# Nine table loads gathered in the last three key steps, their exponentials in the last ten query steps

## The diff under test

GpSimd issues the nine pieces' loads three at a time in key steps 17, 18 and 19, in place of one in each of steps 10 to 18. ScalarE does its ten table steps (the exponential of the sinks, six of A, three of B) in query steps 6 to 15, in place of 1 to 10.

```diff
@@ ScalarE, query steps @@
             square(NE + tt)
             if 1 <= tt <= NE - KPOOL:
                 key_scale(KPOOL + tt - 1)
-            if 1 <= tt <= 10:
-                table_step(tt - 1)
+            if 6 <= tt <= 15:
+                table_step(tt - 6)
@@ GpSimd, key steps @@
-            if e >= 10:
+            if e >= 17:
                 POOL.wait_ge(s_red, e + 1)
-                load_tab(e - 10)
+                for k in range(3):
+                    load_tab(3 * (e - 17) + k)
```

## What the kernel has to compute

```python
p = jax.nn.softmax(s + bias[None], axis=-1)            # neighbourhood attention (A), bias from rpb
...
s = jnp.where(valid[None, :, None, None], s + bias[None, None], NEG_INF)   # sliding window (B), bias from t5_table
e = jnp.exp(s - m)
p = e / (jnp.sum(e, axis=-1, keepdims=True) + jnp.exp(sk - m))
```

## Baseline

| | us |
|---|---|
| device time, median of 3 (lowest, highest) | 952.55 (944.98, 954.39) |
| profiled execution, its device time | 946.25 |
| profiled execution, span of the slowest core | 945.2 |
| TensorE busy | 910.8 (96%) |
| VectorE busy | 398.3 (42%) |
| ScalarE busy | 320.2 (34%) |
| GpSimd busy | 255.1 (27%) |

### Profiler output for the unedited kernel

How to read it: one execution, slowest core, us unless ns; L and a number is a source line. 1 busy time by engine, 2 the same in 40 slices (tenths; PEclk the granted TensorE clock), 3 DMA queues, 4 the chain that set the end, 5 groups by cost and what they waited for, 6 DMA issues and landing times.

```text
span 945.2 us, 16316 instructions; the slowest of 8 cores (935.1 to 945.2 us)
## 1 busy us (share of the span) xinstructions
PE 910.8 (96%) x5507; PEld 445.7 (47%) x5610; DVE 398.3 (42%) x624; ACT 320.2 (34%) x530; POOL 255.1 (27%) x328
## 2 busy tenths in 40 slices
PE   5799999999999999999999999999999999999998
PEld 2455544455554444444444444444444444444444
DVE  2577657776665566777834211122111221121211
ACT  3454366478887884122332210011101111011100
POOL 5248969833322423644412300000000000000000
PEclk9899999999999999999999999999999999999999
DMA  8989976578647853999785952200031000310012
GB/s 188 240 185 187 143 150 105 94 160 185 163 107 147 188 138 97 196 230 302 217 191 120 184 103 89 89 1 1 1 111 68 1 1 17 118 45 1 0 45 90
DMA packets 77458, 110.98 MB, mean 117 GB/s; under 512 B 35265, under 2 KB 51393, under 8 KB 77122
## 3 DMA queue, kind: packets, MB, share of 16 engines
q1 hardware_dynamic: 63986, 73.10, 27.2%
q0 software_dynamic: 13392, 36.84, 24.1%
HBM read 107.84 MB, written 27.83 MB: 144 GB/s over the span
## 4 chain that ended last, share of the span: by engine, by line
PE 84%; DMA 8%; issue 3%; DVE 2%; ACT 2%; POOL 1%; DVEq 0%; ACTq 0%; POOLq 0%; SPq 0%
PE ps L572 32%; PE ps L684 15%; PE ps L348 13%; PE ps L462 9%; DMA xt<-xe 5%; PE ps L542 4%; PE ps L518 2%; PE ps L526 2%; DMA out<-xt 2%; PE ps L414 2%; PE ps L438 2%; DMA gts<-sg 1%; PE ps L674 1%; PE ps L479 1%; PE ps L495 1%
## 5 line engine op out<-in xcount | busy, mean ns | idle before, releaser
L572 PE MATMUL ps<-hT,WGU 128*128 128x512 bf16 x1378 | 303.8, 379 | 1.6
L572 PEld LDWEIGHTS ps<-hT,WGU 128*128 128x128 bf16 x1408 | 137.6, 98 | 165.2
L1047 ACT ACTIVATE sgb<-ps 128x512 f32<-128x512 f32 x88 | 52.5, 597 | 359.9 <-PE ps L572 359.9
L834 DVE TENSOR_TENSOR uT<-ps,sgb 128x512 bf16<-128x512 f32 x88 | 60.8, 691 | 248.1 <-ACT sgb L1047 248.1
L684 PE MATMUL ps<-WD,uT 128*128 128x512 bf16 x647 | 142.4, 379 | 0.7
L462 PE MATMUL ps<-hT,wgr 128*128 128x512 bf16 x477 | 119.4, 380 | 4.4 <-issue 2.4
L684 PEld LDWEIGHTS ps<-WD,uT 128*128 128x128 bf16 x660 | 64.6, 98 | 77.9
L1181 POOL TENSOR_SCALAR sg<-th 128x512 bf16<-128x512 f32 x64 | 41.7, 657 | 125.4 <-ACT th L996 68.9
L462 PEld LDWEIGHTS ps<-hT,wgr 128*128 128x128 bf16 x512 | 44.2, 98 | 56.3 <-issue 13.8
L919 DVE TENSOR_TENSOR x2t<-ps,x2t 128x1024 f32<-128x1024 f32 x15 | 18.4, 1225 | 123.5 <-PE ps L684 123.5
L542 PE MATMUL ps<-Wout,yT 128*128 128x512 bf16 x248 | 58.7, 379 | 1.4 <-DVE xt L818 1.1
(11 more groups left out here) (110 smaller groups left out, 975.8 us busy)
## 6 DMA issues: line engine op xcount, KB each, us to landing
xt<-xe SPq DMA_DIRECT2D x29, 512.0 KB, 8.2
WGU<-w_gu POOLq DMA_DIRECT2D x22, 512.0 KB, 8.7
gts<-sg SPq DMA_DIRECT2D x64, 128.0 KB, 3.8
gl<-gts SPq DMA_DIRECT2D x32, 256.0 KB, 7.5
out<-xt SPq DMA_DIRECT2D x16, 512.0 KB, 7.0
x2t<-out SPq DMA_DIRECT2D x16, 512.0 KB, 3.3
out<-x2t SPq DMA_DIRECT2D x15, 512.0 KB, 2.7
WD<-w_dn POOLq DMA_DIRECT2D x22, 256.0 KB, 20.9
```

What stands on the lines that cost most here:

```text
L572: ins = PE.matmul(bank(2 * s + half), lhsT=WGU[j][:, half, c, :], rhs=hT[:, c, u * 512:(u + 1) * 512], start=(c == 0), stop=(c == 7))
L834: DVE.tensor_tensor(out=uT[j][:], in0=bank(2 * s + 1), in1=sgb[s][:], op=ALU.mult).then_inc(s_u, 1)
L1047: ACT.activation(out=sgb[s][:], in_=bank(2 * s), func=AF.Silu).then_inc(s_silu, 1)
```

## Expected

TensorE was taken to bound the kernel throughout, 911 of 945 us. The terms, -0.5 us in the key steps and +0.3 us at the handover, summed to about nothing: 951.5 us, range 944.5 to 957.

## Timing with the edit

Change in run time: +0.53%.

| | before | changed |
|---|---|---|
| device time, median of 19 executions each, us | 950.25 | 955.18 |
| lowest, us | 944.98 | 951.48 |
| profiled execution, device time, us | 946.25 | 957.56 |
| its spans by core, 0 to 7, us | 945.2, 937.2, 943.0, 937.9, 944.0, 935.1, 942.2, 936.4 | 951.3, 943.7, 951.1, 943.8, 952.7, 938.5, 956.5, 946.8 |

The ratio is 1.0053, with a 95% interval of 1.0031 to 1.0075: the change makes the kernel slower by about 5 us. (Both series hold two executions of over 980 us; in those of the changed kernel the cores of one die ran at a lower clock, and the ratio leaves all four out.)

A forecast was written before the change was run, and what follows sets the result against it.

The forecast's parts named there:

- the sum's term for the burst: Last key steps: nine gathered transfers may slow key transposes and the last value store; stall of 2 to 4 us more probable.
- some 3 us of room: First query tile: normalized at 133.38 us, its bank wanted at 137.62, so some 3 us of delay would fit.
- The strongest way to the other side: Burst holds last value store, GpSimd's first power waits 8 us or more, key transposes stall similarly: 962 us; over 1% slower, 0.07.
- The exponentials: Query steps: ScalarE's exponentials of 1.26 us move into steps with 2.43 us idle, against about 1.5; nothing reaches TensorE.
- The 0.3 us at the handover: Handover from query steps to attention A: the last exponential pushes the first tanh by about 0.3 us.
- The 0.5 us credited: Key steps: nine issues, 5.2 us, leave GpSimd's earlier steps; TensorE's short gaps there hardly depend on them, gain 0.5 us.
- GpSimd's own work: Last three key steps: GpSimd's work grows by about 4.1 us, just fitting 4.27 us idle ahead of the first query power.

## Looking back

### Why the prediction was wrong

The forecast was "about nothing", 951.5 us, with 88% on a change within 1%; measured were 955.18 against 950.25 us, a ratio of 1.0053 (1.0031 to 1.0075), slower beyond doubt. The loss of 0.5% lies within that 1%, and the median in the range of 944.5 to 957 us, but the range came from the spread of the kernel before: the sum held no loss, and the change has one.

The main cause: gathering the nine table loads into 9 us makes the last store of values land 9 to 19 us after its issue, against at most 6.3 us before. GpSimd waits for that store ahead of its first power, the inverse root with which VectorE normalizes the first query tile, and TensorE stands idle for 2.3 to 12.3 us in the query steps. With only the loads moved the ratio was 1.0067; with only the exponentials moved it was 1.0005; with both moved and GpSimd's wait for the store placed behind its seventh power it was 1.0004 (0.9979 to 1.0028), while the store landed as late as before that edit.

**The step that failed** is the sum's term for the burst. The nine transfers, it said, "may slow the key transposes and the last store of values"; it took a stall of 2 to 4 us as the more probable one and entered zero because there were "some 3 us of room". The room was rightly read: on every core the gap of TensorE was GpSimd's idle time less 3.6 us, and 0.55 us of that idle time are there without the wait. The size of the stall was not: GpSimd stood idle for 5.9 to 15.9 us. It was judged by single transfers that land 4.6 to 7.5 us after issue when spread out (the six of A's table; the three of B's took 4.5 to 6.2), as if nine at once would do so too. In the stretch from 110 to 155 us of the changed kernel the nine loads are all that GpSimd's queue holds, and the engines' time on it was 39.8% of 45 us, 17.9 us of all sixteen engines. The line of the DMA queues for that stretch, on core 0 (packets, MB, share of the engines' time):

```profile
q0 software_dynamic: 1296, 2.75, 39.8%
```

And from 119.7 us, the first load, to 139.5, when the store had landed, at a DMA share of 0.96:

```profile
q0 software_dynamic: 1161, 2.53, 84.3%
```

Such a backlog, issued from 119.7 us on, can't end before 137.6 (an estimate from the 17.9 us), and the store landed at 139.3, 13.8 us after its issue. Put against 3 us of room, that gives a delay of several microseconds, not zero. The Trainium skill says, in DMA: Bandwidth & Descriptors, section Issuing engines are not separate DMA queues, that transfers issued by different engines run on the same sixteen DMA engines and interleave; the trace agrees, as SyncE's store on its own queue took 13.8 us beside GpSimd's loads.

A smaller part was missed as well. The prediction counted GpSimd's added issues only up to the first power, but the column of ones that the last store needs stands behind them: on core 0 the store went out 3.1 us after the copy of its values began, where it was 1.0 before.

**The strongest way to the other side** named this very chain, the store, the first power, TensorE, with a wait of 8 us or more and a time of 962 us. Its mechanism was the one that happened, on all eight cores, with idle times of 5.9 to 15.9 us. Its price was too high by some 7 us. The chance of 0.07 was for a loss over 1%, which did not come; what the forecast lacked was the same chain at half the price.

**The end.** Two things the sum had not counted, with opposite signs. On the seven cores with gaps of 4.49 us and more the next eight matmuls took 3.20 to 3.57 us in place of 1.89, up to 1.7 us more; on the core with a gap of 2.29 us they took 1.89. On core 0 the granted clock was 1.00 up to the gap, 0.77 over it (137.2 to 144 us), 0.50 for 3.5 us behind it and 0.96 in the 2.5 us after that: it fell from the level of 2.4 GHz to that of 1.2 and came back. The Trainium skill states, in TensorE: Matmul & The Clock Gate, section Part 1: The HAM clock gate, that activity releases the throttle and idleness brings it back; the trace agrees, the fall coming in the gap. And some time is given back: on core 0 attention A's first scores came 8.2 us later than before (193.08 against 184.90), the last use of B's table 6.3 us later (371.3 against 365.0), and the end 6.1 us later (951.3 against 945.2).

**The exponentials** were rightly called free, 1.0005 (0.9975 to 1.0035) with them alone moved. The 0.3 us at the handover did not reach TensorE: the first scores of A come 5.84 us after the first gate matmul both before and after. **The 0.5 us credited** in the key steps were not there: TensorE was busy for 33.92 of the 35 us from 90 to 125 us on core 1 both before and after, although the DMA engines' share there fell from 1.04 to 0.53; over the eight cores it was 33.7 us on average before and 33.5 after. **GpSimd's own work** of 4.1 us more in the last key steps did just fit ahead of the first power: with the wait for the store moved, its first power started at 128.51 us with 0.55 us of idle time ahead of it, released by VectorE.

What stays open: how much the delayed key transposes cost by themselves. With the wait moved, TensorE idled 0.8 us on average from 125 to 160 us with gathered loads, and about 0.1 with spread ones; the ratios, 1.0004 and 0.9981, don't tell them apart.

### What to carry to other kernels

Price a burst of loads by the DMA engines' time, not by the landing time of one: add up the share that such loads take in the trace, lay it behind the issue, and look for every transfer that is issued in that stretch and has a waiter with less room. A wait that stands earlier than the first instruction that needs it (here at least seven powers ahead of the first weight load that overwrites a stored tile) costs nothing until something delays what it waits for; moving it behind them took the loss from 0.5% to 0.04%, with an interval of 0.2% below nothing to 0.3% above. Moving a burst away from one transfer puts it on the next one: with the same loads three steps earlier the kernel was slower by 0.5% again, as they held the key transposes, for which GpSimd's work ahead of the same first power waits.

### What was not expected of the hardware

The nine loads, 2.75 MB as written, took 17.9 us of all sixteen DMA engines on core 0. A store of 130 KB on another engine's queue took 13.8 us to land beside them there and 19.2 us on core 6, against at most 6.3 us before. A like stall came once without gathered loads: in the profiled execution of the kernel with only the exponentials moved, key transposes landed late on core 7 and TensorE stood for 13.22 us; what delayed them there was not found.
